# Attention output projections woven into one accumulated stream, and a query projection that starts from the un-normed residual

**Trace summary.** How to read it: one execution, slowest core, us unless ns; L and a number is a source line. 1 busy time by engine, 2 the same in 40 slices (tenths; PEclk the granted TensorE clock), 3 DMA queues, 4 the chain that set the end, 5 groups by cost and what they waited for, 6 DMA issues and landing times.

```text
span 2323.0 us, 40469 instructions
## 1 busy us (share of the span) xinstructions
PE 2262.8 (97%) x12074; PEld 1937.4 (83%) x12074; DVE 1533.9 (66%) x2475; ACT 1057.7 (46%) x1558; POOL 184.7 (8%) x226
## 2 busy tenths in 40 slices
PE   6999999999798999999999999999999999999997
PEld 5888888888687888888888888888888888888886
DVE  7545566667667888878999999655555555555555
ACT  4444454446444454454444444444444444444443
POOL 1000000000502002221111111000000000000000
PEclk9999999999999999999999999999999999999999
DMA  6655544445454555554444444556556556555553
GB/s 207 227 169 165 181 164 162 147 145 210 132 188 174 174 176 182 183 182 163 163 163 163 162 162 160 180 184 214 192 192 196 190 193 213 191 195 192 191 194 139
DMA packets 114834, 415.63 MB, mean 179 GB/s; under 512 B 12990, under 2 KB 15806, under 8 KB 114166
## 3 DMA queue, kind: packets, MB, share of 16 engines
q1 hardware_dynamic: 114806, 415.29, 53.4%
HBM read 411.01 MB, written 4.24 MB: 179 GB/s over the span
## 4 chain that ended last, share of the span: by engine, by line
PE 95%; DVE 2%; issue 1%; POOL 1%; ACT 1%; DMA 0%; POOLq 0%; DVEq 0%; ACTq 0%; SPq 0%
PE ps L1230 40%; PE ps L1459 30%; PE ps L1233 20%; PE ps L1436 2%; PE ps L1345 1%; PE ps L1327 1%; POOL merged L458 1%; PE ps L1303 1%; DVE move L833 0%; DVE lo L761 0%; PE ps L1336 0%; PE ps L1405 0%; DMA x_t<-x_t 0%; DVE y L1219 0%; DVE ssq_b L845 0%
## 5 line engine op out<-in xcount | busy, mean ns | idle before, releaser
L1230 PE MATMUL ps<-move,hi 128*128 128x512 f32 x3840 | 1388.3, 404 | 19.9 <-DVE merged L767 5.9
L761 DVE TENSOR_TENSOR lo<-raw,hi 128x1024 fp32r<-128x1024 f32 x760 | 931.2, 1226 | 670.8 <-PE ps L1459 335.3
L1233 PE MATMUL ps<-move,lo 128*128 128x256 f32 x3840 | 1039.2, 281 | 0.0
L501 ACT CAST hi<-raw 128x1024 fp32r<-128x1024 f32 x760 | 791.2, 1048 | 214.4 <-DMA raw<-w_down 178.1
L1230 PEld LDWEIGHTS ps<-move,hi 128*128 128x128 f32 x3840 | 719.2, 189 | 180.4 <-issue 18.4
L1233 PEld LDWEIGHTS ps<-move,lo 128*128 128x128 f32 x3840 | 729.1, 190 | 18.4
L509 ACT COPY upper<-ps 128x256 f32<-128x256 f32 x272 | 100.7, 373 | 659.6 <-PE ps L1230 659.4
L1459 PE MATMUL ps<-hi,act_hi 128*128 128x512 f32 x1024 | 315.5, 389 | 2.0 <-DVE lo L761 1.8
L1459 PE MATMUL ps<-lo,act_hi 128*128 128x512 f32 x1024 | 315.3, 389 | 0.0
L1459 PE MATMUL ps<-hi,act_lo 128*128 128x512 f32 x1024 | 315.2, 389 | 0.0
L1459 PEld LDWEIGHTS ps<-hi,act_hi 128*128 128x128 f32 x1024 | 192.0, 188 | 42.9 <-DVE lo L761 1.9
(11 more groups left out here) (165 smaller groups left out, 1021.8 us busy)
## 6 DMA issues: line engine op xcount, KB each, us to landing
raw<-w_u SPq DMA_DIRECT2D x256, 512.0 KB, 3.3
raw<-w_down SPq DMA_DIRECT2D x256, 512.0 KB, 4.3
raw<-w_qk SPq DMA_DIRECT2D x68, 512.0 KB, 3.3
raw<-w_gate SPq DMA_DIRECT2D x64, 512.0 KB, 3.3
raw<-w_out SPq DMA_DIRECT2D x32, 512.0 KB, 3.2
raw<-w_pq SPq DMA_DIRECT2D x32, 512.0 KB, 3.4
raw<-w_v SPq DMA_DIRECT2D x28, 512.0 KB, 3.3
raw<-w_oa SPq DMA_DIRECT2D x16, 512.0 KB, 3.3
```

The source lines that it names most:

```text
L501: nc.scalar.copy(hi[slot][:], raw[slot][:]).then_inc(hi_ready, 1)
L761: nc.vector.tensor_tensor(lo[s % LOS][:], raw[s % RAW][:], hi[s % RAW][:].bitcast(F32), ALU.subtract).then_inc(lo_ready, 1)
L1230: return nc.tensor.matmul(ps[bank][:], hi[slot][:, col:col + P], m, start=first, stop=last)
L1233: return nc.tensor.matmul(ps[bank][:, 0:T], lo[lslot][:, col:col + P], m[:, 0:T], start=False, stop=False, skip_group_check=True)
```

**Old kernel.**

| what | value |
|---|---|
| time, median of 3 runs | 2326.39 us (2325.36 to 2326.71) |
| span of the profiled execution | 2323.0 us |
| TensorE matmul busy | 2262.8 us (97%), 12074 instructions |
| TensorE weight loads busy | 1937.4 us (83%) |
| VectorE busy | 1533.9 us (66%) |
| ScalarE busy | 1057.7 us (46%) |
| GpSimd busy | 184.7 us (8%) |
| DMA | 415.63 MB, 179 GB/s over the span |
| chain that ended last | PE 95%, DVE 2%, issue 1%, POOL 1%, ACT 1% |

**Task.**

```python
h = rms_norm(x, norm_mix_g)
qa, ka, va, qb, kb, vb, ga, gb = split(h @ w_in)
ya = mixer_windowed_gqa(qa, ka, va, bias_a, sink_a) @ w_oa    # w_oa: 1024 x 2048
yb = mixer_dilated(qb, kb, vb, bias_b) @ w_ob                 # w_ob: 512 x 2048
merged = sigmoid(ga) * ya + sigmoid(gb) * yb
x = x + merged @ w_out
h = rms_norm(x, norm_ffn_g)
x = x + peer_ffn(h)      # below
return rms_norm(x, norm_final_g)

# peer_ffn: 8 heads, 2 x 128 sub-keys, 16 of 16384 experts for each token and head
q = (h @ peer_wq).reshape(tokens, 8, 2, 128)
sc = einsum('thcd,hckd->thck', q, peer_keys)
top_s, top_i = top_k(sc, 16)
best_s, best_j = top_k(top_s[..., 0, :, None] + top_s[..., 1, None, :], 16)
gate = softmax(best_s)
out = sum_k gate_k * gelu(u_k . h) * v_k
```

**Patch.**

- `oa` and `ob` become one stage `o` of 24 chunks, a fixed order of one `ob` chunk to two `oa` chunks. The weights are woven in that order before the launch.
- In `o` and `pq` each block is three 256-column products that accumulate in the same PSUM columns (`added`), instead of a 512-column and a 256-column one. There is no upper half to copy and add.
- VectorE weighs the sums by the sigmoids straight from PSUM and adds the branches; GpSimd has no part in it.
- `out` waits for the last merged blocks one at a time.
- `pq` multiplies the residual times `norm_ffn_g`, without the root of the mean square; the top-k goes over those scores, and the factor `rstd` of each token is applied inside the exponential of the softmax. The norm for the expert stage is worked out during `pq` (GpSimd multiplies by `rstd`, ScalarE and VectorE split). The transposes are spread over `pq`, and the store of the residual is issued after the last `pq` load.
- Several loops (`o`, `pq`, ScalarE's `out`) are unrolled.

```diff
+O_ORDER = [("a", 0), ("b", 0), ("a", 1)]
+for _n in range(1, KT // 2):
+    O_ORDER += [("b", _n), ("a", 2 * _n), ("a", 2 * _n + 1)]
+O_DONE = [()] * len(O_ORDER)
+for _c, (_kind, _n) in enumerate(O_ORDER):
+    if _c == 1:
+        O_DONE[_c] = (0,)
+    elif _c > 1 and _kind == "a":
+        O_DONE[_c] = (_n,)
...
-                if name == "oa":
-                    sp.wait_ge(att_ready, 4)
-                    sp.dma_start(x_again[:], A["x_t"]).then_inc(x_again_in, 16)
+            with sp.Fori(0, 2) as it:
+                for s in range(BODY):
+                    load("o", it, s)
+            sp.wait_ge(att_ready, 4)
+            sp.dma_start(x_again[:], A["x_t"]).then_inc(x_again_in, 16)
+            with sp.Fori(2, CHUNKS["o"] // BODY) as it:
+                for s in range(BODY):
+                    load("o", it, s)
             with sp.Fori(0, CHUNKS["out"] // BODY) as it:
                 for s in range(BODY):
                     load("out", it, s)
             for s in range(BODY):
                 load("pq", 0, s)
-            sp.wait_ge(merged_lo, KT + 4)
+            sp.wait_ge(merged_lo, KT)
             sp.dma_start(keys_sb[:], A["keys"]).then_inc(keys_in, 16)
-            sp.wait_ge(x1_copied, 8)
-            sp.dma_start(x1_dram.ap(), x1_nat[:].rearrange("p a d -> p (a d)")).then_inc(x1_out, 16)
             with sp.Fori(1, CHUNKS["pq"] // BODY) as it:
                 for s in range(BODY):
                     load("pq", it, s)
+            sp.wait_ge(x1_copied, 8)
+            sp.dma_start(x1_dram.ap(), x1_nat[:].rearrange("p a d -> p (a d)")).then_inc(x1_out, 16)
             with sp.Fori(0, CHUNKS["u"] // BODY) as it:
...
-            pool.wait_ge(gated_a, KT + 2)
-            with pool.Fori(0, KT // 4) as it:
-                for e in range(4):
-                    n = it * 4 + e
-                    pool.wait_ge(block_summed, n + BLOCK0["ob"] + 3)
-                    pool.wait_ge(sig_ready, KT)
-                    nc.gpsimd.tensor_tensor(merged[e][:], merged[e][:], pick1(gates, n + KT), ALU.mult).then_inc(gated_b, 1)
-                    pool.wait_ge(gated_b, n + 1)
-                    nc.gpsimd.tensor_tensor(merged[e][:], merged[e][:], pick1(gates, n), ALU.add).then_inc(merged_ready, 1)
+            pool.wait_ge(x1_ready, KT)
             nc.gpsimd.iota(iota16[:], [[1, TOPK]], base=0, channel_multiplier=0,
                            allow_small_or_imprecise_dtypes=True).then_inc(iota_ready, 1)
-            pool.wait_ge(move_ready, 8)
+            pool.wait_ge(rstd_done, 1)
+            for q in range(4):
+                part = slice(4 * q, 4 * q + 4)
+                nc.gpsimd.tensor_tensor(xr[:, part, :], x1[:, part, :], rstd[:].unsqueeze(1).to_broadcast([P, 4, T]),
+                                        ALU.mult).then_inc(xr_ready, 1)
+            pool.wait_ge(xr_ready, 4)
+            pool.wait_ge(chunk_used, CHUNK0["u"] + RAW)
             pool.wait_ge(x1_out, 16)
...
+                    if name == "pq":
+                        if s % 2:
+                            n, e = it * 2 + s // 2, s // 2
+                            a.wait_ge(chunk_used, it * BODY + c0 + s + 1 + RAW)
+                            a.wait_ge(key_scores, n + 1)
+                            nc.scalar.copy(query[e][:], ps[e][:, 0:T]).then_inc(block_summed, 1)
...
-            def gate(it, s):
-                n = it * 4 + s + 2
-                both = gates[:].rearrange("p (k n) t -> p k n t", k=2)[:, :, bass.ds(n, 1), :].rearrange("p k a t -> p k (a t)")
+            def sigmoid_of(n):
+                a.wait_ge(block_summed, BLOCK0["gate"] + KT + n + 3)
+                both = gates[:].rearrange("p (k n) t -> p k n t", k=2)[:, :, n, :]
                 nc.scalar.activation(both, both, ACT.Sigmoid).then_inc(sig_ready, 1)
-            a.wait_ge(block_summed, BLOCK0["gate"] + KT + 2 + 2)
-            gate(0, -2)
-            gate(0, -1)
-            with a.Fori(0, CHUNKS["oa"] // BODY - 1) as it:
-                body("oa", it, gate)
-            body("oa", CHUNKS["oa"] // BODY - 1, lambda it, s: gate(it, s) if s < 2 else None)
-            def keep_merged(it, s):
-                for e in range(2):
-                    n = it * 8 + 2 * s + e
+            def keep_merged(c):
+                for n in O_DONE[c]:
                     a.wait_ge(merged_ready, n + 1)
-                    nc.scalar.copy(move[:, bass.ds(n, 1), 0:T].rearrange("p a t -> p (a t)"), merged[s % 2 * 2 + e][:]
-                                   ).then_inc(merged_hi, 1)
-            left = run(a, body, "ob", (keep_merged, 1), carry=True)
+                    nc.scalar.copy(move[:, n, 0:T], merged[n % 4][:]).then_inc(merged_hi, 1)
+            sigmoid_of(0)
+            sigmoid_of(1)
+            for c in range(CHUNKS["o"]):
+                hi_of(CHUNK0["o"], 0, c + 2)
+                if c + 2 < KT:
+                    sigmoid_of(c + 2)
+                if c >= 2:
+                    keep_merged(c - 2)
+            def last_merged(it, s):
+                keep_merged(CHUNKS["o"] - 2)
+                keep_merged(CHUNKS["o"] - 1)
+            left = [(last_merged, 1, 0)]
+            def keep_raw(it, s):
+                if s % 2:
+                    n = it * 2 + s // 2
+                    a.wait_ge(x1_ready, n + 1)
+                    nc.scalar.activation(move2[:, bass.ds(n, 1), 0:T].rearrange("p a t -> p (a t)"), pick1(x1, n), ACT.Copy,
+                                         scale=g_ffn[:, bass.ds(n, 1)]).then_inc(raw_hi, 1)
             def square(it, s):
                 if s % 2:
                     n = it * 2 + s // 2
-                    a.wait_ge(x1_ready, n + 1)
                     a.wait_ge(sq_added, n + 1)
                     nc.scalar.activation(sq1[s // 2 % 2][:], pick1(x1, n), ACT.Square).then_inc(x1_sq, 1)
-            run(a, body, "out", (square, 1), carried=left)
-            def turned(n):
-                a.wait_ge(x1_turned, n + 1)
-                nc.scalar.copy(x1_nat[:, n // 4, (n % 4) * 512:(n % 4) * 512 + 512], ps[TURN_BANKS[n % TURNS]][:]
-                               ).then_inc(x1_copied, 1)
-            a.wait_ge(inv_ready, 2)
-            nc.scalar.activation(rstd[:], work[:], ACT.Sqrt).then_inc(root_ready, 1)
-            for n in range(4):
-                turned(n)
-            for q in range(4):
-                a.wait_ge(norm_ready, 4 * q + 4)
-                nc.scalar.copy(move[:, 4 * q:4 * q + 4, 0:T], h2[:, 4 * q:4 * q + 4, :]).then_inc(norm_hi, 1)
-                turned(4 + q)
+            a.wait_ge(const_in, 16 * 4)
+            left = run(a, body, "out", (keep_raw, 1), (square, 1), carried=left, carry=True,
+                       peel=CHUNKS["out"] // BODY)
+            def root2(it, s):
+                if it == 0 and s == 2:
+                    nc.scalar.preload_act_table(ACT.Sqrt)
+                if it == 1 and s == 0:
+                    a.wait_ge(inv_ready, 2)
+                    nc.scalar.activation(rstd[:], work[:], ACT.Sqrt).then_inc(root_ready, 1)
+                if it == 2 and s == 2:
+                    a.wait_ge(rstd_turned, 1)
+                    nc.scalar.copy(rstd_tok[:], ps[5][:, 0:T].rearrange("p (t k) -> p t k", t=TT)[:, :, 0]).then_inc(rstd_kept, 1)
+            def keep_h2(it, s):
+                k = it * BODY + s - TURN0
+                if 0 <= k < KT:
+                    a.wait_ge(xr_ready, k // 4 + 1)
+                    nc.scalar.activation(move[:, k, 0:T], xr[:, k, :], ACT.Copy, scale=g_ffn[:, k:k + 1]).then_inc(h2_hi, 1)
+            def turned(it, s):
+                k = it * BODY + s - TURN0
+                if s % 2 and 0 <= k < KT:
+                    n = k // 2
+                    a.wait_ge(x1_turned, n + 1)
+                    nc.scalar.copy(x1_nat[:, n // 4, (n % 4) * 512:(n % 4) * 512 + 512], ps[TURN_BANKS[n % TURNS]][:]
+                                   ).then_inc(x1_copied, 1)
...
-            nc.scalar.activation(found_g[:], found_g[:], ACT.Exp).then_inc(soft_ready, 1)
+            for tt in range(TT):
+                nc.scalar.activation(found_g[:, tt, :], found_g[:, tt, :], ACT.Exp, scale=rstd_tok[:, tt:tt + 1]
+                                     ).then_inc(soft_ready, 1)
...
-            def gate_a(it, s):
-                n, e = it * 4 + s, s % 2
-                v.wait_ge(gated_a, n + 1)
-                sum_of(n + BLOCK0["oa"], e, merged[e][:])
-                v.wait_ge(block_summed, n + BLOCK0["oa"] + 3)
-                v.wait_ge(sig_ready, n + 1)
-                nc.vector.tensor_tensor(pick1(gates, n), merged[e][:], pick1(gates, n), ALU.mult).then_inc(gated_a, 1)
-            left = [(keep_gate, 1, N_GATE // 2), (lambda it, s: split_att(3), 1, 0)]
-            left = run(v, body, "oa", (gate_a, 1), carried=left, carry=True)
-            def gate_b(it, s):
-                for e in range(2):
-                    n = it * 8 + (2 * s + e)
-                    m = merged[s % 2 * 2 + e]
```

(226 more changed lines are left out.)

40 lines of the change are left out of this document (19 added, 21 removed).

**Effect.** Run time stayed within half a per cent, down by 0.27%.

The changed kernel takes 2319.4 us (2318.94 to 2319.9) beside 2325.3 us of the kernel before in the same comparison: ratio 0.9973, 95% interval 0.9963 to 0.9983. It is 5.9 us faster, where some 25 us were forecast.

A forecast was written before the change was run, and what follows sets the result against it. TensorE was taken to bound the kernel; 16.4 + 18.6 - 5.2 = 29.8 us won, less 3 to 8 us of new costs, left 25 us and a forecast of 2301 us, between 2293 and 2311.

The forecast's parts named there:

- only holes in its stream can be won: Steady projection stretches: TensorE is always busy at full clock, so only gaps between its products can be gained.
- both holes: Around the second attention projection 16.4 us are lost in 43 us, around the second norm 18.6 in 25; both close.
- 5.2 for the transposes: Around the second norm: the residual's transposes take 5.21 us and stay on TensorE's path, so they are subtracted.
- three short products: For 448 blocks, three 256-column products cost 0.36 us against 0.352 for a 512- and a 256-column one: at most some 3 us.
- The strongest way to a slower kernel: Unhidden weight loads of 0.189 us make 448 x 3 take 254 us instead of 158, kernel 2392 us; slower had 0.03.
- 3 to 8 us come back as new costs: Short products, VectorE's load in the query stage, short waits at two seams and the later residual store cost this together.
- 29.8 us summed: Gain before new costs: 16.4 at the second attention projection plus 18.6 at the second norm, less 5.2 for transposes.

**Why the prediction was wrong.**

The main cause: the kernel after reaches the last stage 25.5 us earlier, and the last stage, whose code is not touched, gives 19.8 back. A new 32-byte tile put that stage's stationary tiles 32 bytes further from the ring of chunks that holds the moving ones, and each 512-column product there takes 233 ns instead of 226. With that tile allocated behind them instead, the changed kernel took 2302.2 us; with the stationary tiles alone moved by 32 bytes in the kernel before, that kernel took 2345.2 us instead of 2325.4.

- That TensorE bounds the kernel and only holes in its stream can be won: half right. The holes were won, but the pace of a product can change with no hole, no wait and the clock full. 3072 products at 6.5 ns more are 20 us.
- That both holes close, 35.0 us lost in them less 5.2 for the transposes, which stay: right in mechanism. TensorE's idle of 12.8 us at the second attention projection is gone, GpSimd's 30 us of gating with it, and the query projection starts at 695 us instead of 723.
- That three short products cost at most some 3 us more than the pair: nearly right. They start every 0.120 us, 0.360 a block against 0.352, 3.6 us over 448 blocks. The strongest way to a slower kernel, loads of 189 ns that no longer hide behind short products, did not occur.
- That 3 to 8 us come back as new costs, leaving 25: at the upper end of that range. One wait of 2.7 us for a late low half is left, and the 24 products behind it cost 1.8 us more (4.64 instead of 2.88 us), at a granted clock of 0.63. With the 3.6 us above, that is 8.1 of the 29.8 us summed, 21.7 left. Measured at the first product that spreads the gates, behind all changed stages, it is 22.4, so that 7.4 came back.
- That the last stage then begins 25.5 us earlier, so close to the 25 forecast, is partly luck. The other 3.1 us come from the expert stage, whose code TensorE runs unchanged: the products of its two small one-hot tiles, which the new tile moved too, take 409.4 us from first to last instead of 412.5. With the new tile behind them they take 412.5 again, and the last stage begins only 22.8 us earlier.
- The step that failed: the sum was taken over the changed stages and the rest was held fixed; what the change does to the pace of the other stages was put at nothing, without a reason. It measured 19.8 us lost in the last stage and 3.1 won in the expert stage, both by addresses. Their source is one line of the change, the allocation of the small tile `rstd_tok` ahead of others. The total of 2301 us, with a range of 2293 to 2311, is where the kernel lies once that line is moved (2302.2 us), not where it lies as written (2319.4).

The rivals for the loss in the last stage fell one by one. The longer, unrolled program: the same program with the tile moved takes 697.1 us there. A start off a multiple of 64 bytes: 64 bytes later costs the same, 717.5 us for the stage against 697.7. A multiple of 128 bytes: 128 bytes earlier costs 17 us. An absolute place: all tiles 32 bytes later cost nothing, 2325.5 us beside 2325.2. With all tiles 32 bytes later but the ring of chunks, which holds the moving operand, the stage took 717.5 us; with ring and stationary tiles both left in place, 697.2 us.

What stays open: why that distance counts, which distances are good, and whether the moving operand or another tile of the ring sets it. One was fast in the last stage, and four others (32 bytes more, by moving the stationary tiles or the ring, 64 more, 128 less, and 32 more for two of the four tiles) cost between 15 and 20 us. Also open is which of the moved tiles makes the expert stage 3.1 us faster at 32 bytes more; at 64 more it is not (412.3 us).

**What to carry to other kernels.**

Compare the pace of the stages that a change does not touch, product for product: over 400 us of the last stage TensorE is busy all the time and waits for nothing in both kernels here, only the count of products in 200 us differs (884 and 859). Do it also when the total agrees with the forecast, since such a stage can become faster too. Put new tiles behind the existing ones, so that the distances between matmul operands stay; where a kernel is bound by TensorE, try a few offsets between stationary and moving tiles, since 32 bytes were worth 20 us in one stage and 7 to 9 us, the other way, in those ahead of it.

**What the runs showed of the hardware.**

- The pace of a TensorE product with 512 moving columns, at the full clock and with no wait, depends on the distance in a partition between its stationary tiles and the ring that holds its moving ones: 226 ns at the old distance, 233 ns at 32 or 64 bytes more. With the ring 32 bytes further from all other tiles, the mean duration of the 512-column projection products fell from 404 to 400 ns. The page "SBUF — State Buffer" of the Trainium skill, section "Who interferes with whom", gives TensorE two independent read ports, one for the moving operand and one for weight loads, and says that it never waits on anyone. By that alone the place of a tile would not change the pace; here, without a wait, it did (stage of 697.7 and 717.5 us), and the measurement decides.
- The cost does not belong to one load. With one load in three coming from a moved tile it was 15.4 of 19.8 us.
- Products of 256 columns, each with its own weight load, start every 0.120 us in an unbroken run of 96 (11.51 us). So a 128 x 128 weight load does not cost its recorded duration, 189 ns on the mean: such loads run beside the products and partly beside each other.
- After one and the same 2.7 us without a product, the granted clock fell in two kernels (0.63 between 719.30 and 723.95 us) and stayed at 1.00 in a third, which differs from them by addresses alone. What decides it is not shown.
